# A transformer layer on eight cores: output made by three engines in three transfers, and x1's sum, turning and value copies moved

## The diff under test

What it does, part by part:

1. `y_mla` becomes two semaphores, one for ScalarE's copies and one for VectorE's; TensorE waits for each pair just before it first uses it, within block b = 0.
2. `turn_x1` moves from after up 0 to after the bias, into banks 0 and 1, in the place of `keep_warm(F_WAIT)`. ScalarE's two copies to `x1_rows` go; `add_x2` reads x1 from PSUM and waits for each half of the turning. Down 0 no longer waits for `x1_rows`. x2 is turned in banks 4 and 5.
3. `sum_added` for x1 moves from after up 1 to its middle.
4. The output: VectorE makes columns 0 to 511 in one instruction and 512 to 767 in a second. Columns 768 to 1023 are scaled by ScalarE into `m.e`, and GpSimd adds x2 to them. Three transfers go out: 256 KB and then the last 128 KB by SyncE, the middle 128 KB by ScalarE.

```diff
@@ sync_program
-    for i in range(0, QUARTERS, 2):
-        sp.wait_ge(s.out_ready, i + 1)
-        sp.dma_start(column_block(io.out, i), column_block(m.out, i)).then_inc(s.out_stored, 16)
-    sp.wait_ge(s.out_stored, 16 * QUARTERS)
+    sp.wait_ge(s.out_ready, 1)
+    sp.dma_start(column_half(io.out, 0), column_half(m.out, 0)).then_inc(s.out_stored, 16)
+    sp.wait_ge(s.out_last, 1)
+    sp.dma_start(column_block(io.out, 3), column_block(m.out, 3)).then_inc(s.out_stored, 16)
+    sp.wait_ge(s.out_stored, 16 * 3)
@@ pool_program
     rstd_row(1, s.e_rstd)
+    pool.wait_ge(s.e_scaled, 1)
+    pool.tensor_tensor(column_block(m.out, 3), column_block(m.e, 3), column_block(m.x2, 3), ALU.add).then_inc(s.out_last, 1)
@@ scalar_program
-        act.activation(m.mix[:, PAIRS + pair, :], ps[:, 4 + pair, 0:OWN], ACT.Copy).then_inc(s.y_mla, 1)
+        act.activation(m.mix[:, PAIRS + pair, :], ps[:, 4 + pair, 0:OWN], ACT.Copy).then_inc(s.y_even, 1)
...
-    for c in range(2):
-        act.wait_ge(s.x1_turned, c + 1)
-        act.activation(column_half(m.x1_rows, c), ps[:, 4 + c, :], ACT.Copy).then_inc(s.x1_rows, 1)
...
-    for i in range(1, QUARTERS, 2):
-        act.wait_ge(s.out_ready, i + 1)
-        act.dma_start(column_block(m.io.out, i), column_block(m.out, i)).then_inc(s.out_stored, 16)
+    act.wait_ge(s.e_rstd, 1)
+    act.wait_ge(s.e_gained, QUARTERS)
+    act.activation(column_block(m.e, 3), column_block(m.e_gained, 3), ACT.Copy, scale=m.rstd_row[:, 1:2]).then_inc(s.e_scaled, 1)
+    act.wait_ge(s.out_ready, 2)
+    act.dma_start(column_block(m.io.out, 2), column_block(m.out, 2)).then_inc(s.out_stored, 16)
@@ vector_program
-        dve.tensor_copy(m.mix[:, PAIRS + pair, :], ps[:, 4 + pair, 0:OWN]).then_inc(s.y_mla, 1)
+        dve.tensor_copy(m.mix[:, PAIRS + pair, :], ps[:, 4 + pair, 0:OWN]).then_inc(s.y_odd, 1)
...
-    dve.wait_ge(s.x1_rows, 2)
     def add_x2(i):
-        dve.scalar_tensor_tensor(column_block(m.x2, i), column_block(m.f_gained, i), m.rstd_row[:, 0:1], column_block(m.x1_rows, i), ALU.mult,
+        dve.wait_ge(s.x1_turned, i // 2 + 1)
+        dve.scalar_tensor_tensor(column_block(m.x2, i), column_block(m.f_gained, i), m.rstd_row[:, 0:1], x1_rows(ps, i), ALU.mult,
                                  ALU.add).then_inc(s.x2_ready, 1)
...
-    for i in range(QUARTERS):
-        dve.scalar_tensor_tensor(column_block(m.out, i), column_block(m.e_gained, i), m.rstd_row[:, 1:2], column_block(m.x2, i), ALU.mult,
+    for cols in (slice(0, 2 * COLS), slice(2 * COLS, 3 * COLS)):
+        dve.scalar_tensor_tensor(m.out[:, cols], m.e_gained[:, cols], m.rstd_row[:, 1:2], m.x2[:, cols], ALU.mult,
                                  ALU.add).then_inc(s.out_ready, 1)
@@ tensor_program
         for k in range(KD):
+            if between and k == KD // 2:
+                between()
             last = pe.matmul(out, w[:, k, :], acts[:, k, :], start=(k == 0), stop=(k == KD - 1))
...
-    pe.wait_ge(s.y_mla, PAIRS)
     for b in range(KD):
         for k in range(PAIRS, KD):
+            if b == 0:
+                pe.wait_ge((s.y_even, s.y_odd)[k % 2], (k - PAIRS) // 2 + 1)
             last = add_mix(b, k)
...
-                last = pe.transpose(ps[:, 4 + c, i * P:(i + 1) * P], m.x1[:, 4 * c + i, HALO:OWN], m.ident)
+                last = pe.transpose(ps[:, c, i * P:(i + 1) * P], m.x1[:, 4 * c + i, HALO:OWN], m.ident)
...
-        if j == 0:
-            pe.wait_ge(s.x1_rows, 2)
...
-            project(U_FF + i, ps[:, (0, 1, 6, 7)[j % 4], z * OWN:(z + 1) * OWN], m.h_own)
-        if (kind, j) == ("up", 0):
-            turn_x1()
-        if (kind, j) == ("up", 1):
-            sum_added(s.x1_added, s.x1_sum)
+            if (kind, j) == ("up", 1):
+                project(U_FF + i, out, m.h_own, lambda: sum_added(s.x1_added, s.x1_sum))
+            else:
+                project(U_FF + i, out, m.h_own)
...
-    keep_warm(F_WAIT, bank=0)
+    turn_x1()
```

More of the change, by code:

```diff
@@ L38 @@
 WARM_UP = 12
-X1_WAIT = 0
-F_WAIT = 4
 POOL_X1 = (2,)
@@ L386, in place @@
     m.x1 = cols("x1", KD)
-    first = taken[0]
-    m.x1_rows = late("x1_rows", D_MODEL)
-    at_start(first)
     m.out = late("out_rows", D_MODEL)
@@ L496, in place @@
     s.uv_done = sem("uv_done")
-    s.y_mla = sem("y_mla")
+    s.y_even = sem("y_even")
+    s.y_odd = sem("y_odd")
     s.mix_sq = sem("mix_sq")
@@ L509, in place @@
     s.x1_turned = sem("x1_turned")
-    s.x1_rows = sem("x1_rows")
     s.row_gains_in = sem("row_gains_in")
@@ L536, in place @@
     s.out_ready = sem("out_ready")
+    s.out_last = sem("out_last")
+    s.e_scaled = sem("e_scaled")
     s.out_stored = sem("out_stored")
@@ L585, in gate_bank, with x1_rows @@
     return ps[:, 6 + q % 2, (q // 2) * COLS:(q // 2 + 1) * COLS]
+def x1_rows(ps, i):
+    return ps[:, i // 2, (i % 2) * COLS:(i % 2 + 1) * COLS]
 def halves(ap):
@@ L1052, in scalar_program @@
         act.wait_ge(s.x2_turned, i + 1)
-        act.activation(quarter(m.x2_T[0], i), ps[:, i % 2, 0:COLS].rearrange("p (k n) -> p k n", k=2), ACT.Copy).then_inc(s.x2_hi, 1)
+        act.activation(quarter(m.x2_T[0], i), ps[:, 4 + i % 2, 0:COLS].rearrange("p (k n) -> p k n", k=2), ACT.Copy).then_inc(s.x2_hi, 1)
     for i in range(FF_TILES + 6, FF_TILES + KD):
@@ L1480, in x2_lo @@
         dve.wait_ge(s.x2_hi, i + 1)
-        dve.tensor_tensor(quarter(m.x2_T[1], i), ps[:, i % 2, 0:COLS].rearrange("p (k n) -> p k n", k=2),
+        dve.tensor_tensor(quarter(m.x2_T[1], i), ps[:, 4 + i % 2, 0:COLS].rearrange("p (k n) -> p k n", k=2),
                           quarter(m.x2_T[0], i).bitcast(F32), ALU.subtract).then_inc(s.x2_lo, 1)
@@ L1608, in sum_added, with project @@
         pe.matmul(ps[:, 7, 0:OWN], m.ones, m.root, start=True, stop=True).then_inc(done, 1)
-    def project(u, out, acts):
+    def project(u, out, acts, between=None):
         w = take(u).rearrange("p (k c) -> p k c", k=KD)
         for k in range(KD):
+            if between and k == KD // 2:
+                between()
             last = pe.matmul(out, w[:, k, :], acts[:, k, :], start=(k == 0), stop=(k == KD - 1))
@@ L1880, in tensor_program @@
         last.then_inc(s.unit_done, 1)
-    keep_warm(X1_WAIT)
     def turn_x1():
@@ L1928, in tensor_program @@
                 pe.wait_ge(s.mean_ready, 4)
-            project(U_FF + i, ps[:, (0, 1, 6, 7)[j % 4], z * OWN:(z + 1) * OWN], m.h_own)
-        if (kind, j) == ("up", 0):
-            turn_x1()
-        if (kind, j) == ("up", 1):
-            sum_added(s.x1_added, s.x1_sum)
+            out = ps[:, (0, 1, 6, 7)[j % 4], z * OWN:(z + 1) * OWN]
+            if (kind, j) == ("up", 1):
+                project(U_FF + i, out, m.h_own, lambda: sum_added(s.x1_added, s.x1_sum))
+            else:
+                project(U_FF + i, out, m.h_own)
     def turn_x2(i):
@@ L1940, in turn_x2 @@
         for k in range(2):
-            last = pe.transpose(ps[:, i % 2, k * P:(k + 1) * P], m.x2[:, (2 * i + k) * P:(2 * i + k + 1) * P], m.ident)
+            last = pe.transpose(ps[:, 4 + i % 2, k * P:(k + 1) * P], m.x2[:, (2 * i + k) * P:(2 * i + k + 1) * P], m.ident)
         last.then_inc(s.x2_turned, 1)
```

## The program it belongs to

```python
mix = jnp.concatenate([y_ret, y_mla], axis=-1) @ w_o[i]     # two attention-like head groups
x = x + rms_norm(mix, g_post_mix[i])                        # this is "x1" below
h = rms_norm(x, g_pre_ffn[i])
u = causal_depthwise_conv(h @ w_up[i], conv_w[i], conv_b[i])
gate, up = u[..., :D_FF], u[..., D_FF:]                     # D_FF = 2816
f = (jax.nn.gelu(gate, approximate=True) * up) @ w_down[i]
x = x + rms_norm(f, g_post_ffn[i])                          # "x2"
e = (p[i] @ w_ple[i]) * jax.nn.sigmoid(x @ w_ple_gate[i] + b_ple_gate[i])
x = x + rms_norm(e, g_post_ple[i])                          # the output
```

## The kernel as it stood

| what | us |
|---|---|
| median of 3 runs | 353.21 |
| lowest, highest of the 3 | 352.15, 398.23 |
| the profiled execution, device time | 352.86 |
| its span on the slowest core (core 3) | 351.3 |
| spans of the other cores | 348.3 to 350.2 |
| TensorE busy in the span | 336.6 (96%) |
| VectorE busy | 216.1 (62%) |
| ScalarE busy | 157.0 (45%) |
| GpSimd busy | 67.8 (19%) |

### Its profile

The page is one execution under the profiler, slowest core; times in us unless marked ns, Lnnn a source line. Parts: engine busy times, 40 slices in busy tenths (PEclk is TensorE's granted clock), DMA queues, the critical chain, the costliest instruction groups (busy, mean ns, idle before and its releaser), DMA issues.

```text
span 351.3 us, 7374 instructions; the slowest of 8 cores (348.3 to 351.3 us)
## 1 busy us (share of the span) xinstructions
PE 336.6 (96%) x2394; PEld 306.2 (87%) x2394; DVE 216.1 (62%) x476; ACT 157.0 (45%) x328; POOL 67.8 (19%) x105
## 2 busy tenths in 40 slices
PE   6989999999999999999999999989999999999992
PEld 6878889899899999978888986989999999999692
DVE  0689896258233155777458135488877666886884
ACT  3475713424212142854456115455544343554663
POOL 2232566326144080022121100000000000000003
PEclk9899999999999999999999999999999999999998
DMA  6998499432100089990000059998999999996001
GB/s 158 305 323 305 150 339 312 163 119 74 49 2 0 2 247 315 327 371 18 0 3 1 2 177 299 343 352 253 311 325 323 315 313 319 336 305 230 2 1 60
DMA packets 20057, 68.92 MB, mean 196 GB/s; under 512 B 2226, under 2 KB 3634, under 8 KB 20020
## 3 DMA queue, kind: packets, MB, share of 16 engines
q1 hardware_dynamic: 19444, 67.58, 59.1%
q10 hardware_dynamic: 576, 0.87, 0.9%
HBM read 67.92 MB, written 0.52 MB: 195 GB/s over the span
## 4 chain that ended last, share of the span: by engine, by line
PE 81%; DMA 5%; DVE 4%; issue 3%; ACT 3%; SPq 2%; DVEq 0%; POOLq 0%; POOL 0%; ACTq 0%
PE banks L1614 25%; PE banks L1533 22%; PE banks L1901 9%; DMA w_raw<-in_w_kvl 5%; PE banks L1811 4%; PE banks L1800 3%; PE banks L1772 3%; PE banks L1945 3%; PE banks L1784 2%; PE banks L1915 1%; PE banks L1766 1%; PE banks L1590 1%; SPq L613 1%; SPq L619 1%; PE banks L1672 1%
## 5 line engine op out<-in xcount | busy, mean ns | idle before, releaser
L1614 PEld LDWEIGHTS banks<-h_own,unit_slot 128*128 128x128 f32 x832 | 96.8, 191 | 1.7
L1614 PE MATMUL banks<-h_own,unit_slot 128*128 128x130 f32 x832 | 97.6, 275 | 0.0
L1533 PE MATMUL banks<-w_kvl,x_part 128*128 128x336 f32 (+1 forms) x504 | 94.5, 347 | 2.8 <-ACT w_kvl L775 1.6
L1533 PEld LDWEIGHTS banks<-w_kvl,x_part 128*128 128x128 f32 x504 | 84.2, 191 | 11.8 <-issue 3.9
L1025 ACT ACTIVATE conv_acc<-up_normed,gains 128x128 f32<-128x128 f32 x44 | 19.3, 486 | 26.5 <-DVE up_normed L1418 26.3
L1901 PE MATMUL banks<-part,ffn_inner 128*128 128x512 f32 x88 | 27.8, 406 | 1.3 <-DVE part_rows L1422 1.3
L1143 DVE SCALAR_TENSOR_TENSOR rope_products<-banks,rstd_x,rope_cos 128x512 f32<-128x512 f32 x8 | 6.0, 750 | 32.8 <-PE banks L1533 32.4
L1431 DVE SCALAR_TENSOR_TENSOR conv_acc<-up_normed,gains,conv_acc 128x128 f32<-128x128 f32 x88 | 25.0, 347 | 1.4 <-ACT conv_acc L1025 1.4
L806 ACT ACTIVATE lat_raw<-banks,rstd_x 128x160 f32<-128x160 f32 x8 | 3.1, 392 | 49.6 <-PE banks L1533 49.6
L757 POOL TENSOR_TENSOR rstd_row<-total_row,neghalf 128x1 f32<-128x1 f32 x2 | 1.1, 551 | 113.6 <-DVE total_row L1465 113.6
L1084 DVE SCALAR_TENSOR_TENSOR w_kvl<-w_raw,w_kvl 128x592 fp32r<-128x592 f32 x16 | 14.6, 925 | 13.4 <-ACT w_kvl L775 13.4
(11 more groups left out here) (236 smaller groups left out, 554.8 us busy)
## 6 DMA issues: line engine op xcount, KB each, us to landing
unit_slot<-in_units SPq DMA_DIRECT2D x98, 512.0 KB, 7.5
w_raw<-in_w_kvl SPq DMA_DIRECT2D x7, 596.0 KB, 13.5
x_row<-in_x_rows SPq DMA_DIRECT2D x8, 512.0 KB, 7.2
x_raw<-in_x_turned SPq DMA_DIRECT2D x6, 512.0 KB, 5.6
row_gains<-in_row_gains SPq DMA_DIRECT2D x2, 512.0 KB
mask_raw<-in_masks SPq DMA_DIRECT2D x1, 640.0 KB, 6.7
consts<-in_consts SPq DMA_DIRECT2D x1, 582.0 KB, 9.9
x_own<-in_x_own SPq DMA_DIRECT2D x1, 520.0 KB, 8.8
```

The lines of the kernel that those rows point to most:

```text
L1533: last = pe.matmul(out, m.x[xi][t][:, k, :], m.w[wi][:, k, a:b], start=(k == 0 and xi + wi == 0), stop=(k == KD - 1 and (xi, wi) == end))
L1614: last = pe.matmul(out, w[:, k, :], acts[:, k, :], start=(k == 0), stop=(k == KD - 1))
```

## On the chip

The edit saved 1.0% of the run time.

| | before | after |
|---|---|---|
| median of 4 runs | 353.07 us | 348.93 us |
| lowest and highest of after | | 348.90, 349.22 us |
| the profiled execution | 352.86 us | 348.90 us |
| its span, core 3 in both | 351.3 us | 347.4 us |

The ratio is 0.9898, interval 0.9882 to 0.9914: faster by 1.0%, some 4 us by the medians, and less than the 2% that the prediction counts as a change. One of the four executions before, of 398.23 us, was in a slower state of the chip and does not enter the ratio. The forecast was 350.3 us, 1.4 above the measured median, which lies 0.07 under the low end of the range (349.0).

What follows compares the result with a forecast made beforehand. TensorE, 81% of the chain of waits, was taken to bound the kernel. Terms -0.55 (values), -2.18 (x1), 0 (x2) and +0.1 (output) sum to -2.6, so 352.86 becomes 350.3 us; range 349.0 to 352.4.

Steps and rivals of the forecast that it cites:

- the places that it lists: TensorE idle 0.67 us before w_o and 1.31 before down 0, 0.87 turning x1, keep-warm matmuls, and the output behind its last matmul.
- I take 0.12 off for them: Entry into w_o: estimated cost of four waits between passes, leaving a gain of 0.55 us, bounds 0 and 0.67.
- 0.29: Before down 0: margin in us by which the supplying chain would be ready ahead of TensorE.
- sum (a): TensorE's own work up to down 0: without the turning and the idle it would reach down 0 at 230.99 us.
- 2.18, as TensorE cannot be passed: x1 stage to down 0: gain of 0.87 turning plus 1.31 stall, taken as the upper bound.
- 9.2: Start of down 0: claimed to come some 9.2 us behind up 0's end, a sign of being right.
- Sum (b), the chain: Chain through x1's sum and ScalarE to down 0: 1.77 and 0.70 us earlier, so down 0 could start at 230.70.
- The x2 stage at 0: Turning x1 in the keep-warm place and reading it from PSUM in x2's blocks: cost 0; PSUM bounds -0.1 and +0.2 us.
- The output at +0.1: Three-way output: no earlier last issue, full transfer engines, 0.1 us slower, bounds -0.4 and +0.6.
- The stall did not stay: Rival before down 0: the stall stays and only the turning's gain remains, 351.6 us; chance 0.10.
- the weights did not bind: Rival in the feed-forward: the weight stream sets the pace, 2.18 us is lost, time 352.4; chance 0.06.
- The clock did not fall: Rival in the gate: without keep-warm matmuls its 96 passes run at 1.2 GHz, 12.3 us more, 362.6; chance 0.05.

Runs made afterwards that it cites:

- run 1: Kernel before with only the values' two semaphores and four waits (part 1): 352.00 us against 351.91, one execution.
- run 8: Kernel after with x1's sum moved back behind the whole of up 1: w_o to down 0 took 29.66 to 29.69 us, 0.77 more in the median.
- run 2: Kernel before with only the x1 changes (parts 2 and 3), old values and output: 349.28 us against 351.91, ratio 0.9926.
- run 4: Kernel before with only x2 turned in PSUM banks 4 and 5 in place of 0 and 1: 352.41 us.
- run 5: Kernel before with three more long-satisfied waits in VectorE's program at the start of x1's stage: 351.60 us against 352.54.
- run 6: Kernel after with two waits fewer in VectorE's program, x2's blocks waiting once a half: 349.83 us.
- run 3: Kernel before with only the three-engine output (part 4): 354.01 us, one execution; tail 4.67 against 4.53.
- run 10: Kernel after with 56 more transposes of x1 ahead of the turning: profiled time 355.81 us.
- run 7: Kernel before without the 4 keep-warm matmuls ahead of x2: 353.16 us against 352.54.

## Afterwards

### Why the prediction was right or wrong

*What bounds the kernel.* Right for the places that it lists: where TensorE stood or worked for nothing, its time came back. It missed one, the pause in the gate, which the change took away without aiming at it.

*Part 1.* Right in mechanism, mis-sized: "I take 0.12 off for them" should have been some 0.02. The stall went whole, 0.67 for 0.55 (run 1), which is the bound.

*Parts 2 and 3.* Right that the stall goes whole and TensorE is late next; the margin was 0.13 (run 8) where I had 0.29, and the normalised block was late next behind the table load, as worked out. Mis-sized by 0.22: sum (a) counted the idle before down 0 from the end of the pass ahead, but a pass that follows on starts 0.25 before that end (after, and run 8). So "2.18, as TensorE cannot be passed" was a false ceiling, and down 0 starts 8.93 behind up 0's end (218.75 + 1.79 = 220.54) and not 9.2. Sum (b), the chain, was nearly right: 2.47, where TensorE's 2.40 and the margin of 0.13 make 2.53.

*The x2 stage at 0.* Right for x2 itself: three blocks took 1.26 with the PSUM input for 1.27 with SBUF, and the turning was ready. What failed is that the stretch behind it was taken to be as before: it gave 0.36 (runs 2, 4, 5, 6). I had compared no start of a VectorE instruction with the end of what released it in the gate; an idle of 0.85 beside ScalarE's 0.46 earlier end stood in the trace of before.

*The output at +0.1.* Right: +0.14 alone (run 3), +0.13 in the kernel after, and by its own steps, the 0.97 of VectorE, the last issue as late as before and the full engines. One step was too long by a little: the first issue is 0.27 later, as forecast, but only half of it reaches the end; the transfers moved at 338 to 356 GB/s in two of the windows, above the 333 of the earlier trace rows.

*The rivals.* The stall did not stay, and the weights did not bind: with TensorE 3.1 us earlier, the stretch from down 0 to x2 took 95.66 to 95.68 on all cores, for 95.66 before. The clock did not fall behind the transposes, and the 64 in a row of run 10 make that more than luck. But its price was badly wrong: I let all 96 passes run at 1.2 GHz, 12.3 us; when the clock did fall (run 7) it was back after some 3.4 us and cost 1.3 to 1.5. At that price the rival is no loss against before: 350.3 + 1.5 = 351.8.

*The total.* Between the two profiled executions lie 3.96 us. 0.63 of them is where the value stage happened to begin; by the stretches the change gained 3.41 less 0.13 of tail, 3.3, where I forecast 2.6; 0.36 of the missing 0.7 is the pause, 0.22 the overlap that the stall had taken, 0.12 the waits. With 3.3 the forecast would have been 349.6, inside the range. That 348.93 came out, below it, is for the most part the start of the value stage, which the change does not touch; the kernel before had medians of 351.91 and 352.58 in two later sets of seven executions, so the 352.86 that I started from was itself 0.3 to 1.0 high. And my range's low end, built from best cases of terms, had no room for a term I did not have.

*What stays open.* Why VectorE pauses 0.36 us at that place when its program is as long as before. That it depends on the count of instructions ahead is shown (run 5 against before). The traces add that it stands between VectorE's 955th and 956th instruction in all five kernels that have it, and that the last transfer of instructions moves with that count. So a fetch of the instruction stream with a boundary just there is likely; that the fetch makes VectorE wait is still argued, as the transfer itself starts only behind the pause. In the kernel after, VectorE has work queued at that count: its 956th instruction, x2's fourth block, starts 0.33 behind the low part ahead of it. The same two instructions stand 0.33 apart in the kernel before, ahead of that count, so no pause shows.

### What to carry to other kernels

A stall on the critical engine can be worth more than its idle time, at down 0 by 0.25 us, since passes that follow on overlap and a stall takes the overlap away; at the entry into w_o, where the passes don't overlap after either, it was worth the idle alone. A small wait behind a copy can be hidden whole by splitting one count into two semaphores that are waited for between the passes. Work that has to be done by TensorE anyway is best put where it would otherwise run warm-up matmuls: transposes held the clock as they did. Splitting the last output over more engines gained nothing here, where its transfers fill the DMA engines and the first of them goes out later.

### What the hardware showed that I had not expected

- Behind 1.55 us without work for TensorE the granted clock fell to 1.2 GHz on 5 of 8 cores and not on the other three, and came back after some 3.4 us (run 7).
- 64 transposes in a row kept 2.4 GHz (run 10).
- The passes of down 0 take the same 1.48 us from start to start with and without a stall ahead; what a stall costs beyond its idle is the 0.25 us by which the first pass would have overlapped the one before it.
- A pause of 0.36 us on VectorE, with no releaser in the profile, comes and goes with one or three satisfied waits added, over 100 us earlier or just ahead; so a run that adds nothing but a wait can gain more than the wait costs (in run 5 the stretch took 144.96 against 145.08 in the median of the cores).
- A satisfied wait on VectorE costs 0.07 us where its chain sets the end; four on TensorE between passes cost 0.02 to 0.03 in all (31.33 against 31.31, and 28.90 after against 28.87 in run 2, from w_o to the end of down 0, medians).
